# A third weight buffer and a new order in the mixers of a two-layer streaming encoder

## The edit

The first table's memory (ktil, and what follows it) holds a third split tile until the tables are cleared, and again for the output product. Tile 2 of a projection is split ahead of the shifted rows; the later tiles alternate. Key rows are copied out of PSUM by ScalarE instead of VectorE; VectorE lays out one of the four tables. Two modulation slabs of each layer's projection are dealt with around the norms behind and ahead of it. The banks, the order behind the projection and the signal for the attention's half of the output product (one for each head) are new.

```diff
-ADA_AT.update({("win", 0, j): 1 for j in (2, 3, 5, 6, 8, 9, 11, 12, 14, 16)})
-ADA_AT.update({("win", 1, j): 1 for j in (3, 6, 9, 12, 15)})
+ADA_AT.update({("win", 0, j): 1 for j in (2, 4, 6, 8, 10, 12, 14, 16)})
+ADA_AT.update({("win", 1, j): 1 for j in (4, 8, 12)})
...
+ADA_AT.update({(name, l): 1 for name, l in (("n2a", 0), ("n2b", 0), ("n1a", 1), ("n1b", 1))})
...
-BETWEEN = {13: [("cache", 0), ("cache", 1), ("cache", 2)], 15: [("ss", "ckv")], 16: [("ss", "kpe")],
+BETWEEN = {13: [("cache", 0), ("cache", 1), ("cache", 2)], 16: [("ss", "ckv"), ("ss", "kpe")],
...
-MLA_ORDER = [("q", 2), ("ss", "q1"), ("kd", 0), ("kd", 1), ("sc", 2), ("q", 3), ("ss", "q2"), ("kd", 2), ("kd", 3),
...
+MLA_ORDER = [("ss", "q1"), ("q", 2), ("kd", 0), ("kd", 1), ("sc", 2), ("kd", 2), ("kd", 3), ("q", 3), ("ss", "q2"),
...
-UBANK = (6, 7, 4)
+UBANK = (6, 7, 2)
+SCORES = (6, 2, 6, 7)
...
+        wx = sb("wx", 2 * D, F32R)[:, :]
...
+        def weight_buffer(n):
+            l, j = divmod(n, NP + KD)
+            if j in (2, NP + 2):
+                return 2
+            return j % NP if j % NP < 2 else (j % NP + 1) % 2
+        def weights(n):
+            b = weight_buffer(n)
+            return (wx[:, 0:D], wx[:, D:2 * D]) if b == 2 else (wm_hi[:, b], wm_lo[:, b])
+        def next_weights(j, tiles_):
+            n = {0: 3, 1: 4, 2: None}.get(j, j + 2)
+            return None if n is None or n >= tiles_ else n
...
+                else:
+                    modulation(("n1a", l))
                 sum_x_squares(l, "n1")
+                modulation(("start", 0) if l == 0 else ("n1b", l))
...
-                    pe.wait_ge(sem("hm_split"), 2 * l + half + 1)
+                    if half == 0:
+                        pe.wait_ge(sem("hm_split"), l + 1)
...
+                            if half and j == 0:
+                                pe.wait_ge(sem("om_split"), 4 * (l - 1) + k + 1)
...
+                if l == 0:
+                    modulation(("n2a", l))
                 sum_x_squares(l, "n2")
                 if l == 0:
-                    for b in range(8):
+                    modulation(("n2b", l))
+                    for b in range(2):
                         pe.wait_ge(bank_free[b], PLAN["before the dense layer"][b])
...
-                for j in range(2):
+                for j in range(3):
                     round_weights((NP + KD) * l + j)
...
+                def keep_k_rows(h):
+                    name = ("kd", l, h)
+                    take(act, name)
+                    s = ps(name)[:, 0:384].rearrange("p (g n) -> p g n", g=3)
+                    A(kd_tok[:, 0:2, 128 * h:128 * h + 128], s[:, 0:2], ACT.Copy).then_inc(sem("kd_tok_ready"), 1)
+                    A(kd_tok[0:32, 2, 128 * h:128 * h + 128], s[0:32, 2], ACT.Copy).then_inc(sem("kd_tok_ready"), 1)
...
-                keep_k_rows(0)
-                keep_k_rows(1)
+                select_scores(l, 2)
                 norm_q(2)
...
-                for h in range(HEADS):
-                    if h >= 2:
-                        take(pool, ("sc", l, h - 2))
+                for h in (0, 1, 3):
+                    if h == 3:
+                        take(pool, ("sc", l, 1))
                     lay_out_queries(l, h)
```

More of the change, by code:

```diff
@@ L111, in ada_order @@
     for l in range(DEPTH):
+        if l:
+            places += [("n2a", 0), ("n2b", 0), ("n2c", 0), ("n1a", 1), ("n1b", 1)]
         places += [("win", l, j) for j in range(NP)] + [("att", l, i) for i in range(7)]
@@ L138 @@
 for _l in range(DEPTH):
+    if _l:
+        STREAM += [("ada", 0, n, 3072) for place in ("n1a", "n1b") for n in ada_slabs((place, 1))]
     for _j in range(11):
@@ L147 @@
     if _l == 0:
+        STREAM += [("ada", 0, n, 3072) for place in ("n2a", "n2b") for n in ada_slabs((place, 0))]
         STREAM += [("up", 0, j, 2048) for j in range(NF)] + [("down", 0, j, FF) for j in range(KD)]
@@ L170, in fills @@
     return 16 * (at // NSLOT + 1)
[L173 removed]
+BETWEEN = {13: [("cache", 0), ("cache", 1), ("cache", 2)], 16: [("ss", "ckv"), ("ss", "kpe")],
            18: [("ss", "cq"), ("sc", 0), ("rotk",)], 19: [("sc", 1), ("q", 0)], 20: [("q", 1), ("ss", "q0")]}
[L176 removed]
[5 rows of a table removed]
[L182 to L184 removed]
+MLA_ORDER = [("ss", "q1"), ("q", 2), ("kd", 0), ("kd", 1), ("sc", 2), ("kd", 2), ("kd", 3), ("q", 3), ("ss", "q2"),
[5 rows of a table added]
+LOW = {("kd", 0): 1, ("kd", 1): 2, ("kd", 2): 1, ("kd", 3): 2, ("vt", 0): 1, ("vt", 1): 2, ("vt", 2): 1, ("vt", 3): 2,
+       ("q", 0): 4, ("q", 1): 5, ("q", 2): 4, ("q", 3): 5, ("q", 4): 4, ("q", 5): 5, ("k", 0): 0, ("rotq", 0): 4,
+       ("k", 1): 5, ("rotq", 1): 0, ("k", 2): 4, ("k", 3): 5, ("k", 4): 0, ("k", 5): 4, ("k", 6): 5, ("k", 7): 0,
        ("cache", 0): 6, ("cache", 1): 7, ("cache", 2): 3, ("rotk",): 5}
[L186 removed]
+UBANK = (6, 7, 2)
+SCORES = (6, 2, 6, 7)
 ATT_ORDER = (("scores", 1), ("scores", 0), ("onT",), ("scores", 2), ("ada", 2), ("turn", 1), ("ada", 3), ("weigh", 1),
@@ L213, in psum_plan @@
             ada(("start0", 0))
-        use(("ss", l, "n1"))
-        if l == 0:
+            use(("ss", l, "n1"))
             ada(("start", 0))
+        else:
+            ada(("n1a", l), (4, 5))
+            use(("ss", l, "n1"), 5)
+            ada(("n1b", l), (4, 5))
+        at[0] = 0
         def between(name):
@@ L223, in between @@
                 if name[1] % 2 == 0:
-                    use(("scs", l, name[1] // 2), 7)
-                use(("sc", l, name[1]), (6, 2)[name[1] % 2])
+                    use(("scs", l, name[1] // 2), (7, 0)[name[1] // 2])
+                use(("sc", l, name[1]), SCORES[name[1]])
             elif kind == "intra":
@@ L229, in between @@
             elif kind == "ss":
-                use(("ss", l, name[1]), 3)
+                use(("ss", l, name[1]), 7 if name[1] == "kpe" else 3)
             elif kind == "v":
-                use(("v", l, name[1]), 5)
+                use(("v", l, name[1]), 1)
             elif kind == "ada":
-                ada(("att", l, name[1]), (5, 2))
+                ada(("att", l, name[1]), (4, 5))
             elif kind != "inter":
@@ L247, in psum_plan @@
             if kind == "scores":
-                for part, b in {1: (("1a", 0), ("1b", 1)), 0: (("0a", 2), ("0b", 3)), 2: (("2", 5),)}[what[0]]:
+                for part, b in {1: (("1a", 0), ("1b", 1)), 0: (("0a", 3), ("0b", 4)), 2: (("2", 5),)}[what[0]]:
                     use(("s", l, part), b)
@@ L251, in psum_plan @@
                 for h in range(HEADS):
-                    use(("onT", l, h), (5, 6, 7, 4)[h])
+                    use(("onT", l, h), (5, 6, 7, 2)[h])
             elif kind == "turn":
@@ L268, in psum_plan @@
         for k in range(2, KD):
-            use(("wo", l, k))
-        use(("ss", l, "n2"))
+            use(("wo", l, k), k - 2)
         if l == 0:
+            ada(("n2a", l), (6, 7))
+        use(("ss", l, "n2"), 7)
+        if l == 0:
+            ada(("n2b", l), (6, 7))
+            ada(("n2c", l), (6, 7))
             plan["before the dense layer"] = list(count)
@@ L333, in build @@
         arena = sb("arena", ARENA)
+        scope[0] = ExitStack()
+        wx = sb("wx", 2 * D, F32R)[:, :]
+        scope[0].close()
+        scope[0] = in_mixers
         ktil = sb("ktil", NB_ * T)
@@ L507, in mixer_tile, with tile_in_buffer_before @@
             return ("p" if name == "win" else "wo", l, j), slot_of(at) * SLOTW + (j % 2) * D, at
+        def weight_buffer(n):
[6 more added lines that the diff above has]
+            return (wx[:, 0:D], wx[:, D:2 * D]) if b == 2 else (wm_hi[:, b], wm_lo[:, b])
+        def tile_in_buffer_before(n):
+            earlier = [m for m in range(n) if weight_buffer(m) == weight_buffer(n)]
+            return earlier[-1] if earlier else None
+        def next_weights(j, tiles_):
+            n = {0: 3, 1: 4, 2: None}.get(j, j + 2)
+            return None if n is None or n >= tiles_ else n
         VBLK = ((0, 128), (128, 128), (256, 32), (288, 128), (416, 128))
@@ L644, in _ @@
                     modulation(("start0", 0))
+                else:
+                    modulation(("n1a", l))
                 sum_x_squares(l, "n1")
+                modulation(("start", 0) if l == 0 else ("n1b", l))
                 if l == 0:
-                    modulation(("start", 0))
                     pe.wait_ge(sem("tables_loaded"), 16)
@@ L655, in tile_product @@
                     for k in range(KD):
-                        w = [x[:, n % 2, 128 * k:128 * k + 128] for x in (wm_hi, wm_lo)]
+                        w = [x[:, 128 * k:128 * k + 128] for x in weights(n)]
                         last = three(o[:, 0:T], w, hm_hi[:, k * T:(k + 1) * T], hm_lo[:, k * T:(k + 1) * T],
@@ L665, in _ @@
                         pe.wait_ge(sem("mixer_lo"), (NP + KD) * l + j + 1)
-                        w = [x[:, j, 128 * k:128 * k + 128] for x in (wm_hi, wm_lo)]
+                        w = [x[:, 128 * k:128 * k + 128] for x in weights((NP + KD) * l + j)]
```

(126 more changed lines are left out.)

2 lines of the change are left out of this document (1 added, 1 removed), and 10 rows, old and new, of the table MLA_ORDER.

## The computation

```python
mod = silu(c) @ ada_w[l] + ada_b[l]              # sh1, sc1, g1, sh2, sc2, g2
h = rms(x, norm1_w[l]) * (1 + sc1) + sh1
proj = h @ w_in[l]                               # 1024 -> 2752: hq, hf, hi, hg, cq, ckv, kpe
k = (1 - lb) * sigmoid(-hf); logf = log1p(-k); q = silu(hq); v = hi
b = cumsum(logf)                                 # gated linear recurrence, 4 heads of 128
o = (q * exp(b)) @ s0 + causal_decayed_scores(q, k, b) @ v
o_hg = rms(o) * silu(hg)
q = rms(rms(cq) @ wqb); kv = rms(ckv) @ wkvb     # latent attention, 4 heads
o_mla = rms(attend(q, rms(k_nope), kpe, v))
x = x + g1 * (concat(o_hg, o_mla) @ w_o[l])
h = rms(x, norm2_w[l]) * (1 + sc2) + sh2
x = x + g2 * (swiglu(h) if l == 0 else top2_experts(h))
```

## The kernel as it stood

| | |
|---|---|
| time, median of 3 (range) | 1812.39 us (1811.21 to 1813.22) |
| profiled execution | 1811.24 us, span 1809.4 us |
| TensorE busy | 1660.8 us, 92% |
| VectorE busy | 1280.4 us, 71% |
| ScalarE busy | 1063.8 us, 59% |
| chain that ended last | PE 85%, DVE 7%, ACT 3%, issue 2%, DMA 2% |
| TensorE's granted clock, mean | 0.963 |

### One profiled run, no edit

How to read it: one execution, slowest core, us unless ns; L and a number is a source line. 1 busy time by engine, 2 the same in 40 slices (tenths; PEclk the granted TensorE clock), 3 DMA queues, 4 the chain that set the end, 5 groups by cost and what they waited for, 6 DMA issues and landing times.

```text
span 1809.4 us, 26839 instructions
## 1 busy us (share of the span) xinstructions
PE 1660.8 (92%) x9270; PEld 1376.1 (76%) x9270; DVE 1280.4 (71%) x1482; ACT 1063.8 (59%) x1295; POOL 113.5 (6%) x117
## 2 busy tenths in 40 slices
PE   6987888999989879849999999999999999999995
PEld 3775567999978745737888888888888888888884
DVE  3455555555445554457989889988898898898985
ACT  4353444444344434446777777777777777777772
POOL 1022010000000400000001000010010000100000
PEclk8998998999989989968999999999999999999998
DMA  9860452445436123158999999999999999999992
GB/s 387 309 246 1 181 198 99 163 162 194 148 120 251 70 105 131 55 213 291 391 359 384 381 355 391 374 357 389 366 380 381 355 391 375 357 383 372 378 374 106
DMA packets 111403, 494.16 MB, mean 273 GB/s; under 512 B 8048, under 2 KB 8352, under 8 KB 98928
## 3 DMA queue, kind: packets, MB, share of 16 engines
q1 hardware_dynamic: 107136, 479.60, 70.4%
q0 software_dynamic: 3840, 12.57, 1.9%
q10 hardware_dynamic: 368, 1.19, 0.2%
HBM read 484.97 MB, written 8.35 MB: 273 GB/s over the span
## 4 chain that ended last, share of the span: by engine, by line
PE 85%; DVE 7%; ACT 3%; issue 2%; DMA 2%; DVEq 0%; SPq 0%; ACTq 0%; POOLq 0%
PE bank L1124 17%; PE bank L1092 11%; PE bank L1093 11%; PE bank L1096 11%; PE bank L597 8%; PE bank L599 7%; PE bank L598 7%; PE bank L633 2%; PE bank L1109 1%; PE bank L605 1%; PE bank L769 1%; PE bank L778 1%; DVE wm_lo L1623 1%; ACT wm_hi L1217 1%; DVE w_lo L2200 1%
## 5 line engine op out<-in xcount | busy, mean ns | idle before, releaser
L2200 DVE TENSOR_TENSOR w_lo<-xring,w_hi 128x2048 fp32r<-128x2048 f32 x224 | 513.1, 2290 | 77.0 <-ACT w_hi L1514 65.1
L1514 ACT ACTIVATE w_hi<-xring 128x2048 fp32r<-128x2048 f32 x224 | 428.0, 1911 | 5.3 <-PE bank L1096 5.3
L1092 PE MATMUL bank<-w_hi,hg_hi 128*128 128x512 f32 x896 | 362.6, 405 | 0.6 <-DVE hg_lo L2205 0.6
L1093 PE MATMUL bank<-w_hi,hg_lo 128*128 128x512 f32 x896 | 350.5, 391 | 0.0
L2200 DVE TENSOR_TENSOR wd_lo<-xring,wd_hi 128x2048 fp32r<-128x2048 f32 x112 | 256.6, 2291 | 16.9 <-ACT wd_hi L1514 15.4
L1514 ACT ACTIVATE wd_hi<-xring 128x2048 fp32r<-128x2048 f32 x112 | 215.0, 1919 | 59.0 <-PE bank L1124 58.7
L1096 PE MATMUL bank<-w_lo,hg_hi 128*128 128x512 f32 x896 | 240.8, 391 | 0.0
L1096 PEld LDWEIGHTS bank<-w_lo,hg_hi 128*128 128x128 f32 x896 | 168.6, 188 | 35.5 <-DVE w_lo L2200 0.5
L1092 PEld LDWEIGHTS bank<-w_hi,hg_hi 128*128 128x128 f32 x896 | 168.8, 188 | 33.5 <-DVE hg_lo L2205 1.0
L1093 PEld LDWEIGHTS bank<-w_hi,hg_lo 128*128 128x128 f32 x896 | 169.3, 189 | 31.4
L597 PE MATMUL bank<-hm_hi,wm_hi 128*128 128x288 f32 x480 | 152.8, 318 | 29.0 <-DVE hm_lo L1660 11.0
(11 more groups left out here) (323 smaller groups left out, 2535.5 us busy)
## 6 DMA issues: line engine op xcount, KB each, us to landing
xring<-w_moe SPq DMA_DIRECT2D x336, 1024.0 KB, 6.4
ring<-w_ada SPq DMA_DIRECT2D x32, 1536.0 KB, 8.8
ring<-w_win SPq DMA_DIRECT2D x22, 1024.0 KB, 5.1
ring<-w_up SPq DMA_DIRECT2D x22, 1024.0 KB, 4.7
ring<-w_down SPq DMA_DIRECT2D x8, 1408.0 KB, 5.9
ring<-w_wo SPq DMA_DIRECT2D x8, 1024.0 KB, 5.2
ring<-w_wqb SPq DMA_DIRECT2D x2, 1152.0 KB, 5.5
ring<-w_wkvb SPq DMA_DIRECT2D x2, 1024.0 KB, 4.7
```

The costliest lines, as they stand in the source:

```text
L1092: mm(banks[r % 2][:, :], hg_hi[:, k], part(w_hi, k), start=k == 0, stop=False)
L1093: mm(banks[r % 2][:, :], hg_lo[:, k], part(w_hi, k), start=False, stop=False)
L1514: A(w_hi[:, p] if p < 2 else wd_hi[:, r % 2], xpiece[:, r % 2, p], ACT.Copy).then_inc(sem("hi_done"), 1)
L2200: v.tensor_tensor(lo, xpiece[:, r % 2, p], hi.bitcast(F32), ALU.subtract).then_inc(sem("lo_done"), 1)
```

## Timing with the edit

The kernel now needs 2.9% less time.

The changed kernel takes 1759.22 us (median; 1758.77 to 1759.48) against 1812.07 us for the kernel before in the same comparison: a ratio of 0.9706, with a 95% interval of 0.9691 to 0.972. That is 53 us faster, where 22 us were forecast. One further execution took 8533.76 us and is left out of every number here.

A forecast was written before the change was run, and what follows sets the result against it. The prediction took TensorE, busy in 92% of the span, to bound the kernel, so its waits and work inside the two mixers count. Its terms, 7 + 4 + 11 = 22 us, gave 1790 us, range 1775 to 1806 us.

The forecast's parts named there:

- the stretch behind the projection: Behind each layer's projection: fewer TensorE waits, about 6 us per layer, and a clock falling less; counted as 11 us.
- three waits of one layer, 11.8 us: Behind the second layer's projection: reciprocal roots 5.3 us, key copies' bank 3.9 us, query tables 2.6 us; to be halved.
- The half clock: Behind the projection: granted clock 0.87, TensorE busy 60.70 of 80 us; the clock may fall less, no separate size.
- the third buffer and the moved slabs: Buffer at projections and output products: 7 us. Four modulation slabs moved from projections to gaps around norms: about 4 us.
- A table on VectorE: Behind the projection: one table by VectorE, among the changes to halve the 11.8 us of waits; no size alone.
- Key copies holding the roots on ScalarE: An early copy awaiting transposes holds all roots; with waits doubled and slabs badly placed, about 1820 us; slower: chance 0.10.

## Looking back

### Why the gain was more than twice the forecast

The direction was right and the place too: the stretch behind the projection was named as the largest gain. What failed is the size of that step. It was put at 11 us of the 22 us forecast, and it gave 47.8 us of the span's 52.5 us. The main cause of the outcome is that TensorE's waits between projection tile 15 and the attention scores fell from 44.0 to 14.7 us in the two layers, and that its clock there no longer fell to the half level: its busy time dropped from 184.8 to 166.3 us, of which one moved slab makes 1.9 us.

- **The waits were counted too few.** The forecast took three waits of one layer, 11.8 us, and halved them for each layer. These three alone fell to 0.7 us in layer 1. The trace of the kernel before listed 8.5 us more beside them there, ahead of chunk, query, key and value products. TensorE's whole idle time in the stretch was 21.6 and 22.4 us, and two thirds of it went. The four waits that the sum left out (total us, times, longest us):

```profile
PE bank L725 <- DVE qpe L1604: 2.7, 1, 2.7
...
PE bank L769 <- DVE arena L1604: 2.2, 1, 2.2
PE bank L778 <- DVE ktil L1604: 1.8, 1, 1.8
PE bank L787 <- DVE arena L1604: 1.8, 1, 1.8
```

- **The half clock was seen and not priced.** The forecast read a clock of 0.87 and put nothing into the sum for it. In the kernel before, 390 matmuls from tile 21 to the attention scores of layer 1 were busy 60.86 us at a mean clock of 0.89; after the change the same 390 took 52.53 us at 1.00. That is 8.3 us in one layer, beside 10.8 us of waits. The Trainium skill ("TensorE: Matmul & The Clock Gate", section "What's actually happening") describes an array clock that is gated to half when the engine has been idle. This case's traces agree on the two levels: one 288-column matmul came every 0.24 us behind a pause of 3.7 us and every 0.13 us in full flow. The stretch in the kernel before (length, busy time by engine, clock, DMA share, GB/s):

```profile
628.86:706.01 77.15, 60.86 (x390) 39.62 (x389) 35.62 (x95) 30.03 (x90) 4.17 (x3) 0.89 0.24 89
```

- **Which parts did it.** Three parts of the change each carry a share. With the latent norms put back to their old places the kernel took 1774.8 us instead of 1759.2 us: there the logarithm that frees TensorE's bank stands behind eight exponentials of a query table on ScalarE, and TensorE waited 3.7 us for it. With the key rows copied by VectorE again it took 1769.1 us. The kernel before with only these two parts took 1789.5 us instead of 1812.6 us. With everything behind the projection, but without the third buffer and the moved slabs, it took 1760.6 us. So the two parts together give some 23 us, and the new order of tiles, tables and scores, with its bank plan and the smaller edits beside it, some 29 us on top of them. From tile 21 to the attention scores the kernel with only the two parts took 73.39 and 73.49 us, the changed kernel 58.06 us in either layer. Which step of the new order carries most of the 29 us was not tried and stays open, but for the table in the next point.
- **A table on VectorE** was counted among the helps. It gave nothing: with all four tables on GpSimd again the kernel took 1757.3 us.
- **Key copies holding the roots on ScalarE**, the way in which the time was to end on the slower side, did not happen. TensorE's waits for the key rows' bank and for reciprocal roots both left the list; what is left there is 0.9 us, once in a layer, for a bank that the copies of the value rows give back.
- **The third buffer and the moved slabs** were put at 7 and 4 us. The stages up to tile 15 did become shorter, by 11.0 us in both layers. But the net gain of the two is about nothing: without them the kernel took 1760.6 us. The step that failed was that the third tile could be split ahead of the output product at no cost. On VectorE its rest stands before the modulation sums and waits there for ScalarE; TensorE's wait for the bank of those sums grew from 1.6 and 2.4 us to 5.9 and 6.6 us, and behind it all of the next 24 matmuls in layer 0, and 18 of them in layer 1, came 0.24 us apart, at half clock. With that one line put behind the sums the kernel took 1743.9 us, 15 us less. So the change as made gave back more than the two were forecast to bring. Beside that kernel the one without the third buffer and the moved slabs (1760.6 us, from another comparison) is 15 to 17 us slower: the gain that was forecast for the two, 11 us, is there once the line stands right.

The two kernels show what the pause costs behind itself. These are the 24 matmuls of the output product's first half in layer 1, before (behind a pause of 2.4 us) and after the change (behind 6.6 us), with the columns length, busy time by engine, clock, DMA share, GB/s:

```profile
735.75:739.01 3.26, 3.26 (x24) 3.26 (x25) 0.10 (x1) 1.11 (x3) 0.93 (x2) 1.00 0.07 18
```

```profile
687.53:692.85 5.32, 5.32 (x24) 5.32 (x25) 0.10 (x1) 0.00 (x0) 0.94 (x2) 0.57 0.05 11
```

The same work takes 5.32 us at a mean clock of 0.57 and 3.26 us at 1.00: a pause that was longer by 4.2 us cost 6.3 us.

### What to carry to other kernels

Where one engine carries the kernel, size a reordering by that engine's whole idle time in the stretch, and add the busy time that it spends there at the lower clock; here the second part was 16.6 of 45.9 us. An instruction that is moved forward on a helping engine holds everything behind it in that engine's order: look which bank or buffer the instructions behind it give back, and to whom. A small release (here sums of 0.2 us) belongs ahead of a large preparation that has to wait for another engine.

### What the runs showed of the hardware

Short pauses of TensorE can cost nearly as much again as they last. With the latent norms at their old places two waits of 3.7 and 2.6 us in tiles 15 to 17 brought 5.65 us of slower matmuls with them.

The length of one pause alone does not tell whether the clock falls. In the kernel before, a mean clock of 0.67 follows a pause of 2.22 us, and in the changed kernel the full clock follows one of 2.38 us. That same pause of 2.38 us, ahead of the same matmul, stands in the kernel whose key rows VectorE copies; there the clock fell, and the first 40 matmuls behind it took 8.75 us instead of 6.13 us. What decides between the two is not shown here. Ahead of the pause of 2.22 us, from 595 us on, lay others of 3.70 and 1.64 us, but the clock had been back at its full level for over 20 us. Ahead of the one with the full clock behind it, from 590 us on, none was above 0.94 us. Both stretches shown begin with the first matmul behind the pause, first the kernel before, then the changed one:

```profile
634.64:637.80 3.16, 3.16 (x9) 2.27 (x10) 2.97 (x5) 1.63 (x8) 0.00 (x0) 0.67 0.00 0
```

```profile
628.66:631.00 2.34, 2.33 (x14) 1.69 (x17) 1.28 (x3) 0.49 (x2) 0.00 (x0) 1.00 0.67 284
```
